# Two transformer stacks on one core: 32 bytes between the parts of the split weights in SBUF

## What was changed

Each part of `w_hi` and `w_lo` takes 1032 floats of a partition's memory, of which the first 1024 are used, so that two neighbouring parts begin 4128 bytes apart where they began 4096 apart. The input rows for lambda, 2048 bytes a partition, have no tensor of their own any more and are loaded into `z_sb`. Tensors made after `w_hi` move with that: `w_lo` by 160 bytes, `const` by 320, those after `lam_in` by 320 less 2048. The program is the same in all else.

```diff
         wend = sb("wend", [P, 4])
-        w_hi = sb("w_hi", [P, PART_DOWN + 1, D], F32R)
-        w_lo = sb("w_lo", [P, PART_DOWN + 1, D], F32R)
+        w_hi = sb("w_hi", [P, PART_DOWN + 1, D + 8], F32R)[:, :, 0:D]
+        w_lo = sb("w_lo", [P, PART_DOWN + 1, D + 8], F32R)[:, :, 0:D]
         const = sb("const", [P, table_dram.shape[1]])
         ada_bias = pcol[:, 2:4, :].rearrange("p n c -> p (n c)")
-        lam_in = sb("lam_in", [P, DEPTH, 4, 64])
+        lam_in = z_sb[:, :, :].rearrange("p l (n c) -> p l n c", n=4)
         lam_tmp = sb("lam_tmp", [P, DEPTH, 2, 64])
```

## The program it belongs to

```python
def first_block(x, p, ...):                      # DEPTH = 2
    for i in range(DEPTH):
        a = rms_norm(h, attn_norm[i])
        proj = a @ w_in[i]
        ...
        mix = jnp.concatenate([y_da, y_ssd, y_gla], axis=-1)
        h = h + mix @ w_out[i]
        f = rms_norm(h, ffn_norm[i])
        h = h + (jax.nn.silu(f @ w_ffn_gate[i]) * (f @ w_ffn_up[i])) @ w_ffn_down[i]
        h = h + jax.nn.sigmoid(h @ ple_w_gate[i]) * (p[i] @ ple_w_proj[i])

def second_block(x, c, ada_w, ...):              # DEPTH_2 = 4
    for i in range(DEPTH_2):
        mod = c_act @ ada_w[i] + ada_b[i]
        ...
        x = x + g1 * y                           # y: one of three kinds of attention
        h = modulate(rms_norm_2(x, norm_gain[i, 1]), sh2, sc2)
        x = x + g2 * swiglu(h, ffn_w_gate[i], ffn_w_up[i], ffn_w_down[i])
```

## Baseline

| | before |
|---|---|
| time, median of 3 | 2239.5 us (2236.68 to 2242.69) |
| profiled execution, own time | 2245.8 us |
| its span | 2244.0 us |
| PE busy | 2139.9 us (95%) |
| PEld busy | 2032.7 us (91%) |
| DVE busy | 1565.3 us (70%) |
| ACT busy | 1161.0 us (52%) |
| DMA | 436.49 MB, mean 195 GB/s |
| mean granted clock of TensorE | 0.986 |
| chain that ended last | PE 82%, DVE 8%, ACT 5% |

### One profiled run, no edit

One profiled execution on the slowest core, in us unless ns is written; L12 is line 12 of the kernel. 1 busy time (PEld: TensorE's weight loads), 2 busy tenths in 40 slices (PEclk: granted clock), 3 DMA queues, 4 the chain that ended last, 5 costly groups with the idle time before them and its releaser, 6 DMA issues.

```text
span 2244.0 us, 44682 instructions
## 1 busy us (share of the span) xinstructions
PE 2139.9 (95%) x17278; PEld 2032.7 (91%) x17278; DVE 1565.3 (70%) x2508; ACT 1161.0 (52%) x2163; POOL 0.2 (0%) x4
## 2 busy tenths in 40 slices
PE   7899999999999999998999999999898999998999
PEld 6788899987889999897999887999787999898999
DVE  6586788756857887666887666788677885665554
ACT  4455554545455455565454545455465545665443
POOL 0000000000000000000000000000000000000000
PEclk9999999999999999999999999999999999999999
DMA  5554599845445998543999443899434996543665
GB/s 151 133 155 142 167 306 307 253 114 130 135 132 190 311 305 247 150 128 96 309 307 283 130 141 105 274 307 303 109 104 147 312 307 200 153 119 101 187 181 149
DMA packets 546489, 436.49 MB, mean 195 GB/s; under 512 B 27680, under 2 KB 472264, under 8 KB 546248
## 3 DMA queue, kind: packets, MB, share of 16 engines
q1 hardware_dynamic: 545208, 433.16, 63.8%
q10 hardware_dynamic: 1168, 1.77, 0.2%
HBM read 433.82 MB, written 1.05 MB: 194 GB/s over the span
## 4 chain that ended last, share of the span: by engine, by line
PE 82%; DVE 8%; ACT 5%; issue 1%; DMA 1%; DVEq 1%; SPq 1%; ACTq 0%
PE bank L718 13%; PE bank L719 13%; PE bank L720 13%; PE acc L718 8%; PE acc L719 7%; PE acc L720 7%; PE bank L936 2%; PE bank L1258 2%; ACT w_hi L1389 1%; DVE w_lo L1931 1%; PE bank L946 1%; PE bank L787 1%; PE bank L788 1%; PE bank L791 1%; PE bank L728 1%
## 5 line engine op out<-in xcount | busy, mean ns | idle before, releaser
L1389 ACT ACTIVATE w_hi<-wslot 128x1024 fp32r<-128x1024 f32 x606 | 628.0, 1055 | 504.3 <-PE acc L720 218.8
L718 PE MATMUL bank<-h_hi,w_hi 128*128 128x256 f32 x2784 | 791.6, 284 | 16.3 <-DVE w_lo L1922 7.6
L720 PE MATMUL bank<-h_hi,w_lo 128*128 128x256 f32 x2784 | 777.6, 279 | 0.0
L719 PE MATMUL bank<-h_lo,w_hi 128*128 128x256 f32 x2784 | 777.6, 279 | 0.0
L1931 DVE TENSOR_TENSOR w_lo<-wslot,w_hi 128x1024 fp32r<-128x1024 f32 x412 | 493.1, 1220 | 193.6 <-ACT w_hi L1389 193.1
L718 PEld LDWEIGHTS bank<-h_hi,w_hi 128*128 128x128 f32 x2784 | 529.9, 190 | 31.6 <-DVE w_lo L1922 13.4
L719 PEld LDWEIGHTS bank<-h_lo,w_hi 128*128 128x128 f32 x2784 | 524.5, 188 | 2.2 <-issue 1.7
L720 PEld LDWEIGHTS bank<-h_hi,w_lo 128*128 128x128 f32 x2784 | 523.9, 188 | 0.0
L718 PE MATMUL acc<-mid_hi,w_hi 128*128 128x256 f32 x1120 | 319.4, 285 | 7.3 <-DVE mid_lo L2467 4.0
L719 PE MATMUL acc<-mid_lo,w_hi 128*128 128x256 f32 x1120 | 313.8, 280 | 0.0
L720 PE MATMUL acc<-mid_hi,w_lo 128*128 128x256 f32 x1120 | 313.8, 280 | 0.0
(11 more groups left out here) (293 smaller groups left out, 3030.4 us busy)
## 6 DMA issues: line engine op xcount, KB each, us to landing
wslot<-in_ada_w_dram SPq DMA_DIRECT2D x192, 512.0 KB, 5.9
wslot<-in_ffn_w_gate_dram SPq DMA_DIRECT2D x88, 512.0 KB, 4.9
wslot<-in_ffn_w_up_dram SPq DMA_DIRECT2D x88, 512.0 KB, 5.5
wslot<-in_ffn_w_down_dram SPq DMA_DIRECT2D x88, 512.0 KB, 4.1
wslot<-in_w_in_dram SPq DMA_DIRECT2D x72, 512.0 KB, 5.3
wslot<-in_sb_w_in_dram SPq DMA_DIRECT2D x48, 512.0 KB, 5.0
wslot<-in_w_ffn_gate_dram SPq DMA_DIRECT2D x44, 512.0 KB, 5.0
wslot<-in_w_ffn_up_dram SPq DMA_DIRECT2D x44, 512.0 KB, 5.5
```

The lines of the kernel that those rows point to most:

```text
L718: pe.matmul(dst, w_hi[:, w, cols], hi, start=start, stop=False, skip_group_check=True)
L719: pe.matmul(dst, w_hi[:, w, cols], lo, start=False, stop=False, skip_group_check=True)
L720: return pe.matmul(dst, w_lo[:, w, cols], hi, start=False, stop=stop, skip_group_check=True)
L1389: return act.activation(dst, src, ACT.Copy)
```

## Forecast, written ahead of the run

The prediction took TensorE to bound the kernel where the change acts. Its terms, TensorE 0, writers -1 to +1 us and setup 0, summed to 2239.5 us, in a range of 2227 to 2253 us.

## Timing with the edit

Change in run time: +1.2%.

The changed kernel took 2268.86 us (median of 4 runs, 2263.15 to 2270.28) against 2238.09 us before (4 runs, 2232.76 to 2242.69): ratio 1.0121, 95% interval 1.0102 to 1.0141. It is slower by some 30 us.

The account below looks back on a forecast made before the run.

Parts of the forecast that it names:

- The terms: TensorE 0: In TensorE's matmuls: the change adds no instruction, byte, semaphore or wait, so their time changes by 0 us.
- Even spacing under little and much traffic: In two stretches, matmuls start 0.11 to 0.12 us apart whatever the memory load; taken to speak against a collision.
- The rival that was priced: Weight reads off their old boundary cost TensorE 2 ns each, 26 us, giving 2265 us; slower by over 0.3%: chance 0.19.
- The mirror case: Equal places make reads or writes collide, new ones part them: 1 ns a matmul, about 2227 us; faster by over 0.3%: 0.19.
- The writers: The copy (1055 ns) and subtraction (1220 ns) beside TensorE might stall less or more: -1 to +1 us.

## Afterwards

### Why the prediction was wrong

**The cause.** The change made the kernel slower because it altered where the split weights lie, modulo 128 bytes, against the activations that TensorE streams while it loads them. Before, all weights lay 64 bytes from the activations modulo 128, and 39% of the groups of three split matmuls (from the start of one group to that of the next) took 340 ns, nearly all others 353.4. After, no part has both its high and its low weights at 64, 4 of 3930 groups came near 340 ns, and the mean went from 348.1 to 353.5 ns. In the changed kernel the part with its weights at 32 and 64 took 360.0 ns in the feed-forward stages, one with 64 and 96 349.4 ns; before, all five took 349. The 13784 distances behind a split matmul that can be matched in the two traces are longer by 25.6 us after (an estimate from the means gives the same: 4595 groups of three, times 5.4 ns, 25 us), and the trace is 24.5 us longer in all. That it is the distance and not the place itself was shown by a pair of kernels without padding: with all weights moved by 64 bytes, to the activations' own place, the kernel took 2279.8 us; with the activations moved by 64 bytes as well, 2237.1 us.

**The step that failed** is "The terms: TensorE 0", that is, that the same matmuls cost TensorE the same time at the new addresses. They cost it 25.6 us more. The zero rested on rows that give an average. A window of 60 us with 518 matmuls says 0.116 us each; I read this as TensorE's own rate, though it was a mixture of 0.1133 and 0.1178 us; the changed layout took the faster one away. "Even spacing under little and much traffic" was read off two stretches as well, and the rival that equal places collide was set aside on it. Spacing that doesn't follow the load on the memory says that the transfers don't disturb TensorE; on TensorE's two own reads, of weights and of activations, it says nothing.

**The rival that was priced**, weight reads that begin "off their old boundary" at 2 ns a matmul, 26 us, had the right size: 5.4 ns a group of three are 1.8 ns a matmul, and its 2265 us are near the measured 2268.9. It stood outside the stated range, which ended at 2253 us. Its reason is wrong where it looks at the weights alone: with the weights moved 64 bytes off their old place and the activations moved with them, the kernel took 2237.1 us. Nor is it a matter of 64-byte lines: steps of 64 bytes between the parts keep every part on one, and the kernel took 2263.5 us.

**The mirror case**, that equal places collide and new ones part them, was priced at 2227 us and held unlikely because no row showed such a collision. The change did not bring it, but a gain of its size exists: high and low weights lay at equal places modulo 256, and with 128 bytes put between them, which moved only `w_lo` and what lies behind it, the kernel took 2217.0 us (ratio 0.989, 0.9862 to 0.9919) and 94% of the groups 340 ns.

**What was right.** The writers did not change: 1054 ns for the copy (1055 before), 1222 ns for the subtraction (1220). The waits of the first matmul of a group (L718) for the low part stayed at 7.7 us (7.6). The moved constants and the shared buffer cost nothing that shows: outside the split matmuls the trace is 1.2 us shorter, and with 128 bytes between the parts, the same shared buffer and moved tensors, the kernel was faster than before.

**The last feed-forward stage** shows that the loss in sum is that of the fast groups. Windows of 160 us, before, then after, of the same work:

```profile
2060.00:2220.00 160.00, 159.84 (x1358) 159.67 (x1357) 81.90 (x96) 70.89 (x98) 0.00 (x0) 1.00 0.65 187
```

```profile
2085.00:2245.00 160.00, 159.84 (x1356) 159.66 (x1355) 82.09 (x98) 70.62 (x97) 0.00 (x0) 1.00 0.66 187
```

Here every group took 352 to 355 ns already before, and the change costs two matmuls in 1358. In a stage with fast groups it costs 6 in 518. The single groups did change here too: after, they took 343 to 365 ns by part, with much the same mean, 353.7 ns against 353.3.

**What stays open.** Why 64 modulo 128 is the good distance, and what is shared between the two reads, is not shown; the runs give only times. That distance and not place counts was shown for weights at 0 alone; for 32 and 96 it is argued. Nor is the place modulo 128 the whole of it: the eight tiles of a part share it, and in part 1 of the changed kernel (96 and 0) their groups took between 348 and 365 ns, in the same order at nearly every pass; and parts 0 and 4, with the same places but other activations beside them, took 352.1 and 349.4 ns. And it is not known what makes a stretch fast or slow in the layout of before: a cadence begins within a group or two behind a gap, as at 288 us, where four transposes come between, and holds until some later gap; not every gap turns it.

The page "TensorE: Matmul & The Clock Gate" of the Trainium skill, section "Step-by-step: what each phase is for", says that the two operands come through two independent read ports and that a load of the next weights takes no read bandwidth from the running matmul. Read as saying that the two never hold each other up, that would leave no room for a layout that matters. The measurement decides against that reading here: the same matmuls and loads took 2217.0 or 2279.8 us by their addresses alone. Whether it is the ports or something behind them, no run shows.

### What to carry to other kernels

Where TensorE is busy throughout and each matmul loads new weights, take the distances between the starts of single matmuls, not their mean over a window: in the kernel before two lengths, 340 and 353 ns, lay behind a mean of 348, and that was the first sign that the layout set the pace. Then try the places of the two operands as a parameter of its own: here 64 bytes between weights and activations modulo 128, and 128 bytes between the high and low weights, were worth 63 us between the worst and the best layout tried (2279.8 and 2217.0 us), with not one instruction changed. Padding by 32 or 64 bytes between the parts, which gave them different places, spoiled the good distance for some of them; so move whole tensors first.

### What was not expected of the hardware

- With the same instructions a trio (three split matmuls, 128 x 128 weights, 256 columns each) takes anything from 339 to 367 ns by the layout, at full granted clock wherever a window was read for it (1.00 at 800 to 860 us in every layout). In the kernel before nearly all lie at two values, 340 and 353.4 ns; in the changed kernel part 3 takes 360.0 ns and part 1 from 348 to 365, tile by tile.
- Both cadences, 340 and 353.4 ns, occur at the same addresses; in the kernel before both went on for tens of microseconds (353 ns from 2060 to 2220 us).
- A load of weights starts some 3 ns after the matmul before it has started, and the distance between the addresses of the two goes with the pace: mean trio 356.1 ns at a distance of 0 modulo 128, 354.2 at 96, 348.1 and 346.5 at 64, and 341.1 at 64 with high and low 128 bytes apart modulo 256.
